# Half of the selected key pages of a paged-attention decoder step moved to a second DMA queue, with the loads and engine orders around them rearranged

## What was changed

- The selected key units whose number in a group of four is 2 or 3 (`BY_POOL`: 8 of the 16, so 32 of the 64 page DMAs) are issued by GpSimd, with semaphores of their own (`selected_full`); GpSimd reads their page addresses itself. SyncE keeps units 0, 1, 4, 5 of each eight.
- GpSimd no longer waits for `pr_log` 4. Behind `ada2` it issues four panels of `ada3`, then the selected keys, then the last two panels of `ada3`, then `w_out`.
- The key loop takes the panels of `ada3` at n = 9, 11, 13, 15, 18, 21.
- ScalarE runs the six `ada_evac(2)` and `turn_evac(0)` behind the two square roots and the 1 MB store.
- VectorE copies the compressed results behind the samples' normalisation and logits.
- In the second series of head pairs the two units of selected values stand inside `pair_rest`, behind its transposes, and no longer in front of `pair_scores`.

```diff
-ADA3_AT = (11, 13, 15, 17, 19, 21)
+ADA3_AT = (9, 11, 13, 15, 18, 21)
...
+BY_POOL = tuple(KV_SK + u for u in range(16) if u % 4 > 1)
...
+        if n in BY_POOL:
+            continue
...
-            nsa_units(KV_SK, 256, lambda r, u: pages_at(r * 32 + u * 4, 8))
+            nsa_units(KV_SK, 256, lambda r, u: pages_at(r * 32 + u * 4, 8), (0, 1, 4, 5))
...
-            pool.wait_ge(N.pr_log, 4)
-            load_ada(SEQ["ada3"], I["mlp_ada_w"][1])
+            load_ada(SEQ["ada3"], I["mlp_ada_w"][1], 0, 4)
+            selected = I["cache_nsa_kv"][0].rearrange("n p a h d -> n p (a h d)")
+            pool.wait_ge(N.c_loaded, 64)
+            for first in (2, 6, 10, 14):
+                found = pages_at(4 * first, 8, mybir.EngineType.Pool)
+                for u in (first, first + 1):
+                    pool.wait_ge(kv_free[u % KVS], (KV_SK + u) // KVS + 1)
+                    for g in range(4):
+                        pool.dma_start(kv[:, u % KVS, g * P:(g + 1) * P],
+                                       selected[found[4 * (u % 2) + g], :, 256:256 + P].rearrange("n p c -> (n p) c")
+                                       ).then_inc(selected_full[u % KVS], 16)
+            load_ada(SEQ["ada3"], I["mlp_ada_w"][1], 4, 6)
...
# pair_rest(i, between): between() stands behind the transposes and cp_tr
+                between()
+                if i >= 4:
                     rows = slice(64 * (h % 2), 64 * (h % 2) + 64)
                     pe.wait_ge(N.cp_tev, h + 1)
...
# TensorE, second series of pairs: units 0 and 1 and the sums first, then
+            pair_scores(4)
+            for i in range(5, 12):
+                pair_scores(i)
+                def two_units():
+                    selected_pv(2 * (i - 4))
+                    selected_pv(2 * (i - 4) + 1)
+                pair_rest(i - 1, two_units)
...
# ScalarE
-            ada_evac(2, bank[2:4])
             act.wait_ge(N.head_sums, 3)
             f(at(ss, (28, 2), (1, 16)), at(ss, (28, 2), (1, 16)), ACT.Sqrt).then_inc(N.head_roots, 1)
-            turn_evac(0)
             act.wait_ge(N.z_normed, 1)
             act.dma_start(O["moba_prompt"].rearrange("(t p) c -> p t c", p=P), z[:, :, MK:MK + 1024]).then_inc(N.z_stored, 16)
             act.wait_ge(N.head_sums, 4)
             f(sss[:, 16:28], sss[:, 16:28], ACT.Sqrt).then_inc(N.head_roots, 1)
+            ada_evac(2, bank[2:4])
+            turn_evac(0)
...
# VectorE: the wait for cmp2_mm and the copies to kvp and kvc move from behind z_normed to in front of mods_evac(2)
```

More of the change, by code:

```diff
@@ L360, in program, with pages_at @@
         kv_free = [sem(f"kv_free{i}") for i in range(KVS)]
+        selected_full = {i: sem(f"selected_full{i}") for i in range(KVS) if i % 4 > 1}
         block = ctx.enter_context(nc.Block())
-        def pages_at(first, n):
-            _, values = nc.values_load_multi_w_load_instructions(pt[0:1, DS(first, n)], [mybir.EngineType.SP], min_val=0, max_val=POOL - 1)
+        def pages_at(first, n, engine=mybir.EngineType.SP):
+            _, values = nc.values_load_multi_w_load_instructions(pt[0:1, DS(first, n)], [engine], min_val=0, max_val=POOL - 1)
             return [DS(v, 1) for v in values]
@@ L408, in moba_units, with nsa_units @@
                                      ).then_inc(kv_full[j], 16)
-            def nsa_units(first, col, runs):
+            def nsa_units(first, col, runs, units=range(KVS)):
                 with sp.Fori(0, 2) as r:
-                    for u in range(KVS):
+                    for u in units:
                         if u % 2 == 0:
@@ L931, in pair_scores, with pair_rest @@
                 last.then_inc(N.pr_s, 1)
-            def pair_rest(i):
+            def pair_rest(i, between=lambda: None):
                 pe.wait_ge(N.pr_p, i + 1)
@@ L993, in turn_keys @@
                 seq = KV_SK + n
-                pe.wait_ge(kv_full[seq % KVS], kv_full_value(seq))
+                if seq in BY_POOL:
+                    pe.wait_ge(selected_full[seq % KVS], 64 * (n // KVS + 1))
+                else:
+                    pe.wait_ge(kv_full[seq % KVS], kv_full_value(seq))
                 if n >= 2:
@@ L1109, in _, with selected_pv @@
             sums(2, own_s)
-            for u in range(16):
+            def selected_pv(u):
                 seq = KV_SV + u
@@ L1116, in _ @@
                 last.then_inc(kv_free[seq % KVS], 1)
[L1117 to L1126, removed]
+            selected_pv(0)
+            sums_spread(3)
+            selected_pv(1)
+            sums(3, own_w)
+            pe.wait_ge(N.cp_ready, 1)
+            pe.wait_ge(N.mods_ready, 4)
+            pe.wait_ge(N.bias_nsa, 16)
+            pair_scores(4)
[5 more added lines that the diff above has]
+                pair_rest(i - 1, two_units)
             own_pv(own_s, VSEL, 0)
@@ L1134, in _ @@
             own_pv(own_w, VWIN, P)
-            pair_step(12, 4, 12)
+            pair_rest(11)
             pe.wait_ge(N.osum_ready, 3)
@@ L1966, in _ @@
             scaled(z_heads, ss, GROUPS[0:1], GAINS[0:2], 2).then_inc(N.z_normed, 1)
-            dve.wait_ge(N.cmp2_mm, 1)
-            cp(kvp, bank[4][0:8, 64:320])
-            cp(kvc, bank[7][:, 0:512]).then_inc(N.kc_copied, 1)
             head_norms(zsf, sss, GROUPS_S, scr, 1, 4)
@@ L1984, in _ @@
             then(own_logits(2, 8))
+            dve.wait_ge(N.cmp2_mm, 1)
+            cp(kvp, bank[4][0:8, 64:320])
+            cp(kvc, bank[7][:, 0:512]).then_inc(N.kc_copied, 1)
             mods_evac(2)
```

## What the kernel has to compute

```python
def adaln(c, w, b):                       # one "conditioning pass": [9, 1024] x [1024, 3072], four in all
    m = (jax.nn.silu(c) @ w + b)[:, None, :]
    return jnp.split(m, 3, axis=-1)
...
z = h @ w_in                              # all head groups in one projection
o_moba = moba_attention(mq, nq_pos, past_m ...)      # keys and values from pages
o_cmp, o_sel = nsa_cmp_sel(nq, kc, vc, ks, vs, ...)  # ks, vs: selected keys and values from pages
o_win  = window_attend(nq, kw, vw, ...)              # the last 512 positions
o = concat(o_moba, g0 * o_cmp + g1 * o_sel + g2 * o_win)
x = x + gate * (o @ attn_w_out)           # then the MLP, the S5 layer, its MLP
```

## The kernel as it stood

| | us |
|---|---|
| three runs | 1235.98, 1223.57, 1229.06 |
| median of the runs | 1229.06 |
| the profiled execution, its own time | 1221.22 |
| its span, first to last instruction | 1219.4 |
| TensorE matmul busy | 1033.6 (85% of the span) |
| TensorE weight load busy | 747.8 (61%) |
| VectorE, ScalarE, GpSimd busy | 421.5, 252.9, 104.1 |

### One profiled run, no edit

How to read it: one execution, slowest core, us unless ns; L and a number is a source line. 1 busy time by engine, 2 the same in 40 slices (tenths; PEclk the granted TensorE clock), 3 DMA queues, 4 the chain that set the end, 5 groups by cost and what they waited for, 6 DMA issues and landing times.

```text
span 1219.4 us, 20861 instructions
## 1 busy us (share of the span) xinstructions
PE 1033.6 (85%) x8308; PEld 747.8 (61%) x8308; DVE 421.5 (35%) x893; ACT 252.9 (21%) x546; POOL 104.1 (9%) x122
## 2 busy tenths in 40 slices
PE   4878999937676766889799999996669889999998
PEld 2556433421331534558688888885558678878887
DVE  0434158972440414451499420003961210010000
ACT  2334121110231323341212332004111111110000
POOL 1100000110000011000011111111002101111110
PEclk9779979966877578799899999997789989999999
DMA  9984549989569389220664444443004425444440
GB/s 324 338 271 139 206 137 354 361 294 395 185 199 383 111 282 331 71 70 1 168 207 140 142 135 142 131 137 105 4 13 138 139 76 161 142 139 136 150 160 36
DMA packets 110345, 215.09 MB, mean 176 GB/s; under 512 B 20464, under 2 KB 57136, under 8 KB 110169
## 3 DMA queue, kind: packets, MB, share of 16 engines
q0 software_dynamic: 37440, 145.86, 35.4%
q1 hardware_dynamic: 70922, 65.15, 16.8%
q10 hardware_dynamic: 1904, 2.94, 0.6%
HBM read 210.63 MB, written 7.48 MB: 179 GB/s over the span
## 4 chain that ended last, share of the span: by engine, by line
PE 65%; DVE 12%; DMA 10%; SPq 6%; ACT 4%; issue 4%; DVEq 0%; ACTq 0%; POOL 0%; POOLq 0%
PE psum L1176 19%; PE psum L1167 17%; DMA sb_arena<-in_cache_moba_kv 5%; PE psum L1359 5%; PE psum L609 3%; SPq L418 3%; PE psum L757 2%; PE psum L668 2%; PE psum L1151 2%; PE psum L793 2%; DVE sb_sq L1905 2%; DVE sb_sq L1909 2%; DMA sb_ring<-in_mlp_w 2%; DMA sb_arena<-in_cache_nsa_kv 2%; SPq L366 2%
## 5 line engine op out<-in xcount | busy, mean ns | idle before, releaser
L1167 PE MATMUL psum<-sb_hT,sb_ring 128*128 128x264 f32 x1024 | 233.3, 391 | 13.4 <-ACT sb_hT L1406 6.8
L1176 PE MATMUL psum<-sb_arena,sb_ring 128*128 128x264 f32 x1024 | 229.1, 386 | 2.6 <-DVE sb_arena L2153 2.4
L1167 PEld LDWEIGHTS psum<-sb_hT,sb_ring 128*128 128x128 f32 x1024 | 197.0, 193 | 48.0 <-issue 6.8
L1176 PEld LDWEIGHTS psum<-sb_arena,sb_ring 128*128 128x128 f32 x1024 | 194.2, 190 | 36.3 <-issue 3.2
L609 PE MATMUL psum<-sb_cst,sb_arena 128*128 128x128 f32 (+4 forms) x457 | 79.2, 313 | 52.1 <-DMA sb_arena<-in_cache_nsa_kv 23.7
L609 PEld LDWEIGHTS psum<-sb_cst,sb_arena 128*128 128x128 f32 (+4 forms) x457 | 56.6, 157 | 72.9 <-issue 26.9
L2160 DVE SCALAR_TENSOR_TENSOR sb_xT<-psum,sb_mods,sb_xT 128x256 f32<-128x256 f32 (+1 forms) x16 | 7.7, 484 | 223.2 <-PE psum L1176 223.2
L793 PE MATMUL psum<-sb_ring,sb_hT 128*128 128x512 f32 (+1 forms) x192 | 79.4, 566 | 0.0
L668 PE MATMUL psum<-sb_ring,sb_cT 128*32 128x512 f32 x384 | 60.4, 724 | 12.8 <-DMA sb_ring<-in_attn_ada_w 10.1
L2153 DVE TENSOR_TENSOR sb_arena<-sb_arena x16 | 19.7, 1256 | 127.0 <-ACT sb_arena L1644 108.1
L793 PEld LDWEIGHTS psum<-sb_ring,sb_hT 128*128 128x128 f32 x192 | 35.5, 190 | 44.2 <-issue 39.8
(11 more groups left out here) (413 smaller groups left out, 1085.0 us busy)
## 6 DMA issues: line engine op xcount, KB each, us to landing
sb_ring<-in_mlp_w POOLq DMA_DIRECT2D x64, 1024.0 KB, 6.1
sb_arena<-in_cache_moba_kv SPq DMA_DIRECT2D x128, 256.0 KB, 6.2
sb_ring<-in_mlp_ada_w POOLq DMA_DIRECT2D x12, 2048.0 KB, 12.7
sb_ring<-in_attn_ada_w POOLq DMA_DIRECT2D x6, 2048.0 KB, 22.7
sb_ring<-in_ssm_ada_w POOLq DMA_DIRECT2D x6, 2048.0 KB, 15.3
sb_ring<-in_attn_w_in POOLq DMA_DIRECT2D x5, 2048.0 KB, 11.9
sb_arena<-in_cache_nsa_kv SPq DMA_DIRECT2D x64, 128.0 KB, 3.4
sb_arena<-in_cache_nsa_kv SPq DMA_DIRECT2D x128, 64.0 KB, 2.2
```

What stands on the lines that cost most here:

```text
L1167: last = mm(bank[m % 4][:, 0:T], panels[:, j, 256 * k + P * ch:256 * k + P * ch + P], hT[:, k, :], start=(k == 0), stop=(k == KC - 1))
L1176: last = mm(bank[2 * pair + c][:, 0:T], panels[:, j, 256 * f + P * c:256 * f + P * c + P], actT[:, 8 * j + f, :], start=(j == 0 and f == 0 ...
```

## Expected

TensorE's chain of waits was taken as the bound, before the output projection with limits differing by stretch (DMA engines, a ScalarE-VectorE chain, SyncE's queue). Savings 5.7 + 14.5 + 18.1 + 3.6 = 41.9 from 1221.2 gave 1179.3, stated 1180; range 1164 to 1208.

## Timing with the edit

The edit saved 3.1% of the run time.

Four runs of the changed kernel have a median of 1190.24 us (1189.66 to 1192.01), four of the kernel before 1226.78; the ratio is 0.9687, 95% interval 0.965 to 0.9724: faster by 3.1%. The forecast was 1180, the range 1164 to 1208. The profiled execution took 1189.66, its span is 1187.9: 31.5 us shorter than the span before, where 41.9 had been summed up. Some executions of one and the same kernel run a few per cent longer at a lower granted clock; medians and ratios here are of the others.

The account below looks back on a forecast made before the run.

Parts of the forecast that it names:

- part 1: Normalisation ahead of the conditioning evacuations: first pair's scores come earlier, 10.4 us less 4.7, net 5.7 us.
- part 2: Four conditioning panels issued earlier, out of the way of the last eight MoBA values: 14.5 us saved.
- part 3: Key loop with selected pages on two queues: 58.5 us instead of 76.6, 18.1 us saved.
- part 4: Selected values multiplied inside the pairs, in TensorE's wait for ScalarE's copy: six places, 3.6 us saved.
- I take 4.7 for both: Before the first pair's scores: 4.7 us deducted for the 1 MB store and two early panels sharing the DMA engines.
- They fit, mostly before 346: Four early panels, 8.4 MB or 21 us, fit in 25.4 us of idle DMA time before the last MoBA values.
- leave earlier than now: GpSimd's queue behind its pages: panels 4 and 5, output projection and first MLP panels are issued earlier; no cost given.
- PEclk near 1 from n = 10: Sign of being right: TensorE's granted clock is high in the key loop from step 10; staying low costs 17.9 us.
- A: GpSimd becomes the key loop's bound at 2.02 us a page: 28.6 us lost, 1208 us; chance 0.13.
- D: Slower than before: a page on GpSimd's queue costs over 2.43 us; at 3.3 us, 1249 us; chance 0.05.
- B: Early panels collide with MoBA values, 1195.5 us, or the clock stays low in the key loop, 1197; chance 0.18.
- C: VectorE holds up GpSimd's page issues in the key loop: 5.5 us lost, 1185 us; chance 0.04.

Follow-up runs that it names:

- e1: Kernel before with only the normalisation moved ahead of the conditioning evacuations; first square to first pair's scores took 47.4 us instead of 56.6.
- e2: Changed kernel with GpSimd's first four panels of the last conditioning pass waiting again for the fourth pair's logarithm; 1203.26 us.
- e3: Changed kernel with every selected key page issued from SyncE again, one queue instead of two; median 1200.33 us.
- e8: Changed kernel with late output-projection panels and only an eighth of the last two conditioning panels loaded; key loop 52.7 us from first to last key score.
- e5_wout_late: Changed kernel with the output-projection panels issued only once the last of 24 key units is turned; 1182.00 us.
- e5_again: The late output-projection panels on the changed kernel measured once more, beside the unaltered changed kernel; 1188.24 us against 1185.98.

## Looking back

### Why the prediction was right, and where its terms were off

The mechanism of all four parts was the forecast's. Sum of the terms by the stages: part 1, 56.5 (two runs without it) - 48.2 (mean of eleven with it) = 8.3; part 2, 63.1 (four runs) - 51.2 (nine) = 11.9; part 3, 72.9 (four runs with one queue) - 57.9 = 15.0; part 4, 3.4 at the same clock. That is 38.6 against 41.9, and the two measured ratios are worth 38 and 43 us (0.0313 and 0.0348 of some 1228). In the profiled pair itself the stages give 7.3 + 12.5 + 14.6 - 2.2 - 1.1, with 0.4 ahead of the first mark: 31.5. The 10 us that it lacks against 41.9 are not one wrong step, and the 38.6 contain two errors that cancel.

- **Part 1**, 5.7 forecast, 8.3 found. The term that was mis-sized is "I take 4.7 for both", the store and the first two early panels. Where the panels are not early (e1 and e2) the stage lasts 47.4 and 47.3, a gain of 9.2 instead of the 10.4 without the deduction, so the store cost at most some 1.2. In the nine profiles with early panels it lasts 48.4 in the mean, about 1 more; but these lie between 46.9 and 51.3, and the two profiles of the changed kernel alone at 49.3 and 46.9, so the panels' share is not clear of the scatter.
- **Part 2**, 14.5 forecast, 11.9 found. That the late panels held up the last MoBA values is shown by e2. The term that was mis-sized is the time of the last eight units: 4.05 us in the forecast, 6.4 in the changed kernel's profile (365.06 to 371.49 above), against 18.5 before. That is 12.1 gained. Two smaller changes nearly cancel. "They fit, mostly before 346" is right, and until then the panels do fall on MoBA values: behind the first scores TensorE waits 1.08, 1.07, 2.03 and 0.39 us for them. But the stretch from the first scores to the last eight units grows by only 1.2 us, since TensorE of the kernel before stood there too, for VectorE:

```profile
345.12 1.54 PE L609 MATMUL psum<-sb_cst,sb_arena 128*128 128x128 f32 x6 [2.78 <-DVE sb_arena L2010]
```

  And from the MoBA values to the first key score it takes 1.7 less, because the first key pages are there (the kernel before waited 1.31 and 0.16 us for them). Why the last eight take 6.4 no run settles: the DMA engines are 0.81 busy from 362.5 to 371.5, and the chain that ended last goes through SyncE's issues up to 364.03 and one landing of 6.44 us. That the two terms together come out right, 20.2 forecast and 20.2 found, is chance: one was 2.6 too low, the other 2.6 too high, for different reasons.
- **Part 3**, 18.1 forecast, 15.0 found in its stage. SyncE's pace as the bound is shown by e3 and a second queue as its remedy too. GpSimd's price was taken at 0.88, the nearest row of its engine, and is 0.537; SyncE's 2.7 for the address read is right at about 2.5; the last page leaves at about 400 (403.3 forecast). The step that failed is the sentence on the queue: panels 4 and 5 and `w_out` "leave earlier than now", as if that were free. Together they are 8.4 MB in front of and beside the window keys. Putting `w_out` back behind the loop returns 2.4 us, making the two conditioning panels small another 2.7 (55.4 - 52.7), which is more than the whole shortfall of 3.1. The granted clock has a part in the second figure: in stage (3) it was low for 26 us in the mean with the late panels and for 22 in e8. Two profiles of one program, e5_wout_late and e5_again, differ there by 1.6 us of time for 4.7 us of low clock, so by an estimate from these some 1.4 of the 2.7 go with the clock. In the changed kernel the clock fell at 415.9, right behind the second stand-still, and again at 426.1, in the wait for window keys; in e8 it did not fall again before the end of the loop. So the forecast's sign "PEclk near 1 from n = 10" held only to 415.9. With the pages at hand and the panels small, what is left in the loop are waits of 6.4 us for VectorE and ScalarE (e8), so TensorE is the bound there, as forecast.
- **Part 4**, 3.6 forecast, 3.4 found at an equal clock. In the profiled execution the stage still grew by 2.2, from 77.1 to 79.3: the forecast had no term for the clock in this stage. It fell some 6 us behind the last key score, in the kernel before too (477.7), and came back after 29 to 47. 14 us more of it than before (47 against 33) at 0.38 is 5.3. In the changed kernel the stretch before the fall and TensorE's wait at it read:

```profile
437.40:443.40 6.00, 4.32 (x52) 3.68 (x48) 2.78 (x5) 2.15 (x4) 0.00 (x0) 0.98 1.03 355
```

```profile
446.95 0.54 PE L624 MATMUL psum<-sb_cst,sb_arena 128*64 128x128 f32 x2 [4.32 <-DVE sb_arena L1965]
```

- **The rivals.** A and D fall with 0.537 us a page; D wanted 2.43. B happened in small part: of the 16.2 us that it takes from parts 1 and 2, about 1 and at most 2.6 were lost. C had no effect here: the 32 page issues took 0.535 to 0.562 us, with VectorE busy 7.42 of the 20.25 us of the first stretch of the loop. So the lock of which the Trainium skill (SBUF — State Buffer, Who interferes with whom) warns did not show. Which of VectorE's operations ran in a two-port mode the trace doesn't tell, so the rule is not refuted.

A page that bears on part 3 is the Trainium skill's on DMA (DMA: Bandwidth & Descriptors, Issuing engines are not separate DMA queues): transfers issued on several engines end up on the same 16 DMA engines, and a second issuing engine saves only the time to initiate them, usually little beside the transfer. The first half is what the window keys met. The second half holds in kind, and its "usually" not here: for 64 KB pages behind addresses read from the page table that saving was 15 us.

### What to carry to other kernels

When a loop waits for small transfers while the DMA engines are half idle, time the issuing queue, address reads included: if one unit costs it more than the unit's work, a second queue is worth the difference, and its price per issue may be well below that of its large transfers. Then ask what stood behind those issues in the queue and now leaves earlier: large panels that come sooner than they are needed fill the DMA engines in front of small transfers that are needed at once. Compare variants stage by stage at marks that all of them have, with the granted clock beside each stage, and only where they were measured side by side: here the clock's chance made 6.9 us in one stage (72.4 to 79.3 with the same order of work), twice the smallest of the four effects.

### What the runs showed of the hardware

- A DMA of 64 KB with its address in a register cost GpSimd 0.537 us to issue, against 0.88 for its 2 MB panels and 0.333 on SyncE; it landed after 2.7 us in the median. The price was the same with the DMA engines 0.20 busy (390.2 to 392.5) and 1.04 busy (375.2 to 380.2). A price is not fixed, though: of SyncE's eight issues of 256 KB window keys five took 0.37 to 0.39 us, and the last two, behind the panels, 5.4 and 5.7 us.
- With the DMA engines full (some 390 GB/s) TensorE stood still for up to 2.4 us in the middle of a group of matmuls with no semaphore pending, 3.3 to 4.4 us in the key loop of each of the eight profiles with two queues and full conditioning panels, also where the output panels came later. With 0.5 MB in place of the 4 MB of conditioning panels it did not. The places are fixed in the program, 126 or 127 matmuls apart, and TensorE goes on 1.3 to 1.6 us after a 16 KB packet of its instruction queue.
- TensorE's clock rose from its low level (0.50, 1.2 GHz) 29 to 47 us behind the last key score: in executions of one and the same program after 37 and 47, of another after 33 and 47. For the first of these the preceding stretch is equal to hundredths. At 0.38 us for each this makes up to 7 us that nothing seen in these runs explains.
